# Reordered loads, shift sums, squares and gate loads in an eight-core hybrid decoder layer

**Trace summary.** How to read it: one execution, slowest core, us unless ns; L and a number is a source line. 1 busy time by engine, 2 the same in 40 slices (tenths; PEclk the granted TensorE clock), 3 DMA queues, 4 the chain that set the end, 5 groups by cost and what they waited for, 6 DMA issues and landing times.

```text
span 292.5 us, 5286 instructions; the slowest of 8 cores (289.7 to 292.5 us)
## 1 busy us (share of the span) xinstructions
PE 278.6 (95%) x1906; PEld 249.3 (85%) x1906; DVE 221.6 (76%) x419; ACT 152.6 (52%) x355; POOL 57.2 (20%) x41
## 2 busy tenths in 40 slices
PE   4599999999999999999999999999999997999993
PEld 3488888888988887888889999999999997899992
DVE  0684699895789977879969496898976965757574
ACT  4464343667849888655353263544536353354440
POOL 1000015520000000000000000390953919400001
PEclk9999999999999999999999999999999999999998
DMA  7999999999988952299999999999999999999702
GB/s 160 336 327 333 337 304 315 316 346 335 343 279 272 287 165 75 74 285 310 359 313 312 320 341 337 344 336 313 306 341 337 342 347 302 306 334 347 266 5 72
DMA packets 24800, 83.94 MB, mean 287 GB/s; under 512 B 2884, under 2 KB 3912, under 8 KB 24776
## 3 DMA queue, kind: packets, MB, share of 16 engines
q1 hardware_dynamic: 24480, 83.47, 87.6%
q10 hardware_dynamic: 296, 0.14, 0.2%
HBM read 83.08 MB, written 0.52 MB: 286 GB/s over the span
## 4 chain that ended last, share of the span: by engine, by line
PE 62%; DMA 26%; DVE 7%; issue 2%; SPq 1%; POOL 0%; ACT 0%; ACTq 0%; DVEq 0%
DMA ring<-w 23%; PE ps L1255 22%; PE ps L1231 12%; PE ps L1518 8%; PE ps L1271 4%; PE ps L1272 4%; PE ps L1273 4%; PE ps L1363 3%; DVE ring L862 3%; DMA head<-head 3%; PE ps L1529 2%; PE ps L1348 1%; DVE w_lo L869 1%; DVE shift_sum L890 1%; PE ps L1491 1%
## 5 line engine op out<-in xcount | busy, mean ns | idle before, releaser
L862 DVE SCALAR_TENSOR_TENSOR ring<-ring,c_row 128x1024 f32<-128x1024 f32 x34 | 41.2, 1222 | 11.0 <-DMA ring<-w 11.0
L1271 PE MATMUL ps<-w_hi,x_hi 128*128 128x512 f32 x120 | 48.0, 400 | 0.0
L1272 PE MATMUL ps<-w_lo,x_hi 128*128 128x512 f32 x120 | 46.9, 391 | 0.0
L1273 PE MATMUL ps<-w_hi,x_lo 128*128 128x512 f32 x120 | 46.9, 390 | 0.0
L812 ACT ACTIVATE cgate<-ps,params 128x128 f32<-128x128 f32 x22 | 10.0, 456 | 47.0 <-PE ps L1255 43.1
L534 POOL TENSOR_TENSOR key_slot<-key_slot,c_act 128x1024 f32<-128x1024 f32 x4 | 7.7, 1915 | 131.2 <-DMA key_slot<-w 131.2
L1255 PEld LDWEIGHTS ps<-h,value_slot 128*128 128x128 f32 x256 | 29.9, 190 | 0.5
L1255 PE MATMUL ps<-h,value_slot 128*128 128x132 f32 x256 | 30.3, 276 | 0.0
L1172 DVE SCALAR_TENSOR_TENSOR cgate<-ps,params,cgate 128x128 f32<-128x128 f32 x44 | 15.4, 350 | 19.6 <-ACT cgate L812 18.8
L1273 PEld LDWEIGHTS ps<-w_hi,x_lo 128*128 128x128 f32 x120 | 22.6, 188 | 4.9
L1271 PEld LDWEIGHTS ps<-w_hi,x_hi 128*128 128x128 f32 x120 | 22.6, 188 | 4.2
(11 more groups left out here) (187 smaller groups left out, 574.9 us busy)
## 6 DMA issues: line engine op xcount, KB each, us to landing
ring<-w SPq DMA_DIRECT2D x52, 512.0 KB, 13.1
key_slot<-w SPq DMA_DIRECT2D x32, 512.0 KB, 19.0
value_slot<-w SPq DMA_DIRECT2D x32, 512.0 KB, 18.7
w_slab<-w SPq DMA_DIRECT2D x14, 512.0 KB, 11.0
w_raw<-w SPq DMA_DIRECT2D x7, 512.0 KB, 13.2
ring<-xr SPq DMA_DIRECT2D x7, 512.0 KB, 11.1
xj<-xj SPq DMA_DIRECT2D x8, 256.0 KB, 12.1
x_raw<-xb SPq DMA_DIRECT2D x4, 512.0 KB, 11.5
```

The source lines that it names most:

```text
L862: v_.scalar_tensor_tensor(out=src, in0=src, scalar=1.0, in1=c_row[:, :], op0=ALU.mult, op1=ALU.mult, accum_out=mod_sum[:, n:n + 1]).then_i ...
L1271: t_.matmul(dst, hi, w_hi[:, k, :], start=(k == 0), stop=False)
L1272: t_.matmul(dst, hi, w_lo[:, k, :], start=False, stop=False)
L1273: return t_.matmul(dst, lo, w_hi[:, k, :], start=False, stop=(k == KT - 1))
```

**Old kernel.**

| | before |
|---|---|
| time, median of 3 (lowest to highest) | 293.59 us (293.53 to 296.68) |
| the profiled execution's own time, and its span | 294.42 us, 292.5 us |
| spans of the eight cores | 289.7 to 292.5 us |
| granted TensorE clock, lowest and highest core | 0.990, 1.000 |
| busy: TensorE matmul, VectorE, ScalarE, GpSimd | 95%, 76%, 52%, 20% |
| DMA | 83.94 MB, mean 287 GB/s |
| the first input weights' two halves (256 KB each), issue to landing | 7.6 us |
| TensorE busy, 12 to 40 us / 40 to 86 us / 180 to 224 us / 224 to 250 us | 27.92 / 45.63 / 44.00 / 24.44 us |
| DMA share and rate, 250 to 275 us, and 275 to 292 us | 1.00, 332 GB/s; 0.18, 63 GB/s |

**Task.**

```python
c_act = silu(c)
shift1, scale1, gate1, shift2, scale2, gate2 = split(c_act @ ada_w + ada_b, 6)
h = rmsnorm(x, norm1_g) * (1 + scale1) + shift1
u, q, k, v = split(h @ w_in, [512, 1024, 1536])
y_pool = pool_mixer(u)                      # trailing means over 2, 4, 8, 16 rows, then a map per group
o = stick_breaking_attention(rms(q), rms(k), v)     # 8 heads of 64, strictly causal
x = x + gate1 * (concat(y_pool, rms(o)) @ w_out)
h2 = rmsnorm(x, norm2_g) * (1 + scale2) + shift2
gate, val = split(causal_conv3(h2 @ w_up), 2)       # 2 x 2816 channels
x = x + gate2 * ((silu(gate) * val) @ w_down)
```

**Patch.** It makes these edits.

- The small `head` tensor (9 KB: the bias of scale1, the norm's gain and the q and k gains) is loaded by SyncE ahead of its stream and no longer as the second load of ScalarE's queue.
- The chunks of ada_w for shift1 come one chunk of input weights later in the stream, and their sums and products move accordingly; `par` is loaded after input chunk 5 and not 3.
- The own squares are summed over the eight channel tiles by three additions and no longer by one strided reduction, one sum and product earlier.
- On TensorE the two `shift_row` products stand between queries 3 and 4 and no longer ahead of the queries; on ScalarE `query_squares` and `query_rstd` come ahead of `row_rstd(3)` and `row_rstd(4)`.
- `ada_sum(16)` leaves its place ahead of `padded_queries` and comes behind the first two `mixed_queries`, as the first of two; sum 18, which was the second, opens step 0.
- The quarters of gate2 are loaded after steps 7, 10, 14 and 17 (before: 4, 7, 10, 13) and used in steps 10, 13, 17 and 20 (before: 8, 11, 14, 17).
- Of the eight squared x2 tiles GpSimd adds the second and third to the first; TensorE waits for that and then sums six tiles, not eight.

```diff
--- before.py
+++ after.py
@@ -69,15 +69,15 @@
 POOL_IN = 5
 DOWN_LAG = 2
 
-SUMS_AHEAD = range(17, 19)
-SUMS_IN = tuple(tuple(range(a, b)) for a, b in ((19, 20), (20, 21), (21, 22), (22, 24), (24, 26), (26, 26), (26, 29), (29, 31), (31, 36)))
+SUMS_AHEAD = range(16, 18)
+SUMS_IN = tuple(tuple(range(a, b)) for a, b in ((18, 20), (20, 21), (21, 22), (22, 24), (24, 26), (26, 26), (26, 29), (29, 31), (31, 36)))
 LAST_SUMS = (range(36, 39), range(39, 40))
 FIRST_OF_MORE = 20
-ADA_FIRST = (0, 1, 2, 3, 4, 5, 8, 6, 9, 7, 10, 11, 12, 13, 14, 15)
+ADA_FIRST = (0, 1, 2, 3, 4, 5, 6, 8, 7, 9, 10, 11, 12, 13, 14, 15)
 ADA_NTH = {**{n: i + 1 for i, n in enumerate(ADA_FIRST)}, **{n: n + 1 for n in range(len(ADA_FIRST), 5 * KT)}}
 
-GATE2_AFTER = {4: 0, 7: 1, 10: 2, 13: 3}
-GATE2_IN = {8: 0, 11: 1, 14: 2, 17: 3}
+GATE2_AFTER = {7: 0, 10: 1, 14: 2, 17: 3}
+GATE2_IN = {10: 0, 13: 1, 17: 2, 20: 3}
 
 FIRST = (("c", KT), ("ident", P))
 SPREAD = 4
@@ -113,8 +113,8 @@
 
     s = []
     for k in range(KT):
-        s += [("ada", k), ("xj", k), ("w", k)] + ([("ada", k + 4)] if k >= 4 else [])
-    s += [("x", 4), ("ada", 12), ("xr", 0), ("ada", 13), ("xo", 0), ("ada", 14), ("xr", 1), ("ada", 15)]
+        s += [("ada", k), ("xj", k), ("w", k)] + ([("ada", k + 3)] if k >= 5 else [])
+    s += [("ada", 11), ("x", 4), ("ada", 12), ("xr", 0), ("ada", 13), ("xo", 0), ("ada", 14), ("xr", 1), ("ada", 15)]
     s += [("q", j) for j in range(KT // 2)] + [("xr", 2), ("xr", 3), ("u", 0), ("xr", 4), ("u", 1), ("x", 5), ("u", 2), ("u", 3)]
     s += [("ada", 16), ("ada", 17), ("ada", 18), ("x", 6), ("xr", 5), ("ada", 19), ("ada", 20), ("x", 7), ("xr", 6), ("ada", 21), ("ada", 22), ("xr", 7)]
     for n in range(23, 5 * KT):
@@ -308,9 +308,9 @@
         s_pool, s_pooled, s_y, s_mixp = (sem("pool_step"), sem("pooled_ready"), sem("pool_map_in_psum"),
                                          sem("pool_mix_ready"))
         s_osq, s_oms, s_orstd, s_mixo = sem("o_squared"), sem("o_mean_squares"), sem("o_rstd"), sem("o_mix_ready")
-        s_proj, s_x2, s_sq2, s_ms2, s_rstd2, s_h2a, s_h2 = (
+        s_proj, s_x2, s_sq2, s_ms2, s_rstd2, s_h2a, s_h2, s_sq2sum = (
             sem("out_proj_in_psum"), sem("x2_ready"), sem("x2_squared"), sem("x2_mean_squares"), sem("x2_rstd"),
-            sem("h2_scaled"), sem("h2_ready"))
+            sem("h2_scaled"), sem("h2_ready"), sem("first_x2_squares_summed"))
         s_xturn, s_xrows = sem("x2_turned"), sem("x2_rows_ready")
         s_gate, s_val = sem("gate_in_psum"), sem("val_in_psum")
         s_cbase, s_ctap, s_conv = sem("conv_base_ready"), sem("conv_tap_added"), sem("conv_ready")
@@ -434,6 +434,7 @@
                 j = slot_of[chunk]
                 sp.dma_start(ring[j][:, :], w[len(W_STREAM) + TILES.index(chunk)]).then_inc(s_ring[j], 16)
 
+            sp.dma_start(head_sb[:, :], head).then_inc(s_head, 16)
             n_w = 0
             for chunk in STREAM:
                 kind, n = chunk
@@ -465,7 +466,7 @@
                     else:
                         sp.dma_start(w_raw[:, n, :], w[n_w]).then_inc(s_slab[n], 16)
                     n_w += 1
-                    if n == 3:
+                    if n == 5:
                         sp.dma_start(par_sb[:, :], par).then_inc(s_par, 16)
                     continue
                 if kind == "tiles":
@@ -556,6 +557,12 @@
             for n in range(KT):
                 shift_of(n)
 
+            pool.wait_ge(s_sq2, 3)
+            for m in (1, 2):
+                if m == 2:
+                    pool.wait_ge(s_sq2sum, 1)
+                g_.tensor_tensor(sq2[:, 0:Q], sq2[:, 0:Q], sq2[:, Q * m:Q * m + Q], ALU.add).then_inc(s_sq2sum, 1)
+
             pool.wait_ge(s_cact, 1)
 
             pool.wait_ge(s_h2, KT)
@@ -570,7 +577,6 @@
         def _(act):
             a_ = nc.scalar
             a_.dma_start(c_one[0:P:P // SPREAD, :], c1).then_inc(s_c1, 16)
-            a_.dma_start(head_sb[:, :], head).then_inc(s_head, 16)
             act.preload_act_table_set("silu_and_others")
             act.wait_ge(s_cps, 1)
             a_.activation(c_row[:, :].rearrange("p (q n) -> p q n", q=SPREAD), ps[:, JOINT:JOINT + SPREAD, 0:D // SPREAD],
@@ -752,10 +758,10 @@
             row_rstd(2)
             key_squares(1)
             key_rstd(1)
+            query_squares()
             row_rstd(3)
-            query_squares()
+            query_rstd()
             row_rstd(4)
-            query_rstd()
             x_high(5)
             key_cols(0)
             for t in range(STEPS):
@@ -1049,18 +1055,21 @@
                     ada_sum(k + 1)
                 if k > 1:
                     w_low(k)
-                if k >= 4:
-                    ada_sum(KT + k - 4)
                 if k >= 5:
-                    shift_product(k - 5)
+                    ada_sum(KT + k - 5)
+                if k >= 6:
+                    shift_product(k - 6)
             x_low(4)
-            for k in range(4, 7):
+            for k in range(3, 6):
                 ada_sum(KT + k)
                 shift_product(k - 1)
             dve.wait_ge(s_sq, 1)
-            v_.tensor_reduce(sq_sum[:, :], sq[:, :, :].rearrange("p k t -> p t k"), AXIS.X, ALU.add).then_inc(s_sqsum, 1)
-            ada_sum(15)
-            shift_product(6)
+            for n in (4, 2):
+                chained(v_.tensor_tensor(sq[:, 0:n, :], sq[:, 0:n, :], sq[:, n:2 * n, :], ALU.add))
+            v_.tensor_tensor(sq_sum[:, :], sq[:, 0, :], sq[:, 1, :], ALU.add).then_inc(s_sqsum, 1)
+            for k in range(6, KT):
+                ada_sum(KT + k)
+                shift_product(k - 1)
             shift_product(7)
             dve.wait_ge(s_rstd, 1)
             v_.tensor_tensor(h_own[:, :, :], x_own[:, :, :], bc(rstd_own[:, :], [P, KT, OWN], 1),
@@ -1079,7 +1088,6 @@
             value_rows(2)
             key_rows(3)
             value_rows(3)
-            ada_sum(16)
             padded_queries()
             dve.wait_ge(s_qpad, 4)
             mixed_queries(0)
@@ -1427,10 +1435,11 @@
             own_mean_squares()
             for k in range(KT):
                 values(4, k)
-            shift_row(0)
-            shift_row(1)
             for k in range(KT):
                 queries(k)
+                if k == 3:
+                    shift_row(0)
+                    shift_row(1)
             pe.wait_ge(s_vraw, 4)
             pooled_input(0)
             query_means()
@@ -1480,8 +1489,10 @@
             pe.wait_ge(s_mixo, PAIRS)
             for m in range(KT):
                 project(m, (GROUPS + 2, GROUPS + 3)).then_inc(s_proj, 1)
-            for m in range(KT):
-                pe.wait_ge(s_sq2, m + 1)
+            pe.wait_ge(s_sq2sum, 2)
+            for m in (0, *range(3, KT)):
+                if m:
+                    pe.wait_ge(s_sq2, m + 1)
                 mm = t_.matmul(ps[:, Z0 + 2, 0:Q], ones[:, :], sq2[:, Q * m:Q * m + Q], start=(m == 0), stop=(m == KT - 1))
             mm.then_inc(s_ms2, 1)
```

**After the run.** The edit cost 0.78% of the run time.

| | before | after |
|---|---|---|
| time, median of 7 (lowest to highest) | 294.06 us (293.53 to 296.68) | 296.17 us (296.03 to 298.61) |
| ratio, 95% interval | | 1.0078 (1.0040 to 1.0116) |
| profiled execution's own time, its longest span | 294.42 us, 292.5 us (core 4) | 296.17 us, 294.2 us (core 1) |
| spans of the eight cores | 289.7 to 292.5 us | 291.0 to 294.2 us |

The kernel became slower by 0.8%; 290.7 us was predicted, in a range up to 292.6 us. The prediction counted its 2.9 us from 293.59 us, the median of three executions; seven gave 294.06 us.

A forecast was written before the change was run, and what follows sets the result against it. TensorE was taken to set the end, busy back to back from about 17 us. The terms -1.3 - 0.6 - 1.6 + 0.6 = -2.9 us, counted from 293.59 us, gave 290.7 us, range 288.9 to 292.6 us.

The forecast's parts named there:

- The start: First key matmul on TensorE: with head loaded first, it starts near 10.8 us and not 12.08 us, 1.3 us gained.
- kept afterwards: TensorE after its first matmuls: the 1.3 us gained at the beginning was claimed to last, as VectorE's splits run ahead.
- VectorE's lead of 4 us: Early stage: VectorE's splits were said to be about 4 us ahead of TensorE, the reason given for keeping 1.3 us.
- Queries: TensorE's wait for q_mix behind sum 16: the sum moves behind, the query squares come earlier, 0.6 us gained.
- Gate loads: TensorE's wait for a ring tile at 244 us: goes with gate2's last quarter four steps later, 1.6 us gained.
- Second norm: Sum of the squared x2 tiles: GpSimd's additions at 0.45 to 0.6 us each make it ready 0.6 us later.
- The way to a slower kernel that was named: GpSimd additions over 1.5 us each, late gate2 quarters stalling steps 17 to 21: 294.1 us; slower by over 1% given 0.04.

**Why the prediction was wrong.**

The kernel was predicted at 290.7 us, 2.9 us less than the 293.59 us then known of the kernel before; that kernel's median of seven is 294.06 us, and the changed one took 296.17 us, 0.8% more (ratio 1.0078, 1.0040 to 1.0116). **The main cause is the new place of the two shift-row products on TensorE, behind four of the eight query steps.** With them alone put back ahead of the queries the changed kernel took 0.9998 (0.9971 to 1.0024) of the time of the kernel before, so the whole loss was gone; the stretch from the own mean squares to the first scores shrank by 2.1 us in every core (24.0 to 21.9 us), and the median core's average span from 292.5 to 290.3 us. With this part alone in the kernel before (and the query squares moved on ScalarE as in the change), that stretch grew to 25.18 us, from 22.81 us in the trace of the kernel before and from 23.50 and 24.02 us in two other kernels with the shift rows in their old place; the time ratio of that kernel, 1.0033 (0.9982 to 1.0084), is too wide to count.

- **What the prediction left out.** It put the new place of the shift rows at nothing, without a reason: it said of this stretch only that the query squares come earlier and that a modulation sum moves. The change puts 3.5 us of queries ahead of the shift rows, and everything that follows hangs on them: in the slowest core ScalarE copied shift_b at 74.7 us, VectorE had been idle for 6.72 us until then, and from there key rows, their squares and sums and the value rows fill both queues up to the first padded queries at 85.1 us. TensorE waits 1.2 us at the query means and 0.5 us for q_mix in every core. The earlier place of the query squares in ScalarE's program could not help, since the instructions ahead of them came late. The Trainium skill says of this, on the page "Perfetto Trace Analysis", section "Tensor Engine Instruction (MATMUL, LD_WEIGHTS)", that "ACT/DVE/GPSIMD are strict FIFO"; the traces agree, as the query squares started at 81.60 us, right after the work ahead of them.
- **The start: 1.3 us gained and "kept afterwards".** The first half was right and too small: the first weight matmul came 1.83 us earlier (11.45 to 9.62 us), as the first input weights took 6.5 us to land and not the 7.6 us that the sum used. "Kept" failed. VectorE's lead of 4 us was the wrong thing to check; what binds TensorE at 57 us is the copy of key block 0 out of PSUM, whose bank key block 4 needs; it stands in ScalarE's program behind the own squares, which wait for x_own. That load does not come earlier with the start: the first key copy was at 56.21 us before and at 56.28 us after. TensorE reached the own mean squares at 62.6 to 64.2 us (medians of the cores) in the four traces with the earlier start and the old order of copies, and at 62.6 to 63.3 us in the three without it. The head tensor's move alone gave a ratio of 1.0008 (0.9975 to 1.0040). With the copy of key block 0 put ahead of the own squares in the changed kernel, the wait went, TensorE was at the own mean squares at 60.58 us and the ratio was 0.9994 (0.9973 to 1.0015). This too took the whole loss away, but as a gain that the kernel before did not have either, since it waited up to 2.05 us at the same place.
- **The granted clock.** The wait for x_own reached 2.7 us, and behind it the two slowest cores of the profiled execution (294.2 and 294.1 us) had a granted clock of 0.87 between 53 and 66 us, where all others had 1.00: part of it at the lower level, 1.2 GHz, with matmul starts 0.43 us apart and not 0.23 us. From the wait's end to the own mean squares such a core took 7.1 us and another 5.5 us. It adds to the slowest core, but it is not the main cause: the slowest core with 1.00 there took 293.7 us, 0.5 us less, and with the shift rows back three cores had the lower clock still and the loss was gone.
- **Queries: 0.6 us less by moving sum 16**, a modulation sum on VectorE, behind the queries that TensorE waits for (q_mix). That wait shrank, but the sum of 1.2 us was only pushed into the attention steps, where VectorE is as much on the path: that stretch grew from 74.82 to 75.95 us. With the sums put back in the changed kernel it was 74.83 us, and the stretch up to the first scores grew from 6.48 to 7.61 us. With the shift rows in their old place and the sums moved, the way from the own mean squares to the attention output's mean took 97.9 us, and 97.8 us in the median core before. The term is about 0 and not -0.6 us. The step that failed is that work moved off one wait was taken to be free behind it.
- **Gate loads: 1.6 us less.** Right in its mechanism, too large in size. The wait for a ring tile went and none came at steps 17 to 21, but only one core of eight had 1.6 us of it, the slowest one of the profiled execution, from whose row the term was taken. The moved gate loads alone gave a ratio of 0.9966 (0.9940 to 0.9991), about -1.0 us, while in the one trace of each kernel the median core gained 0.1 us in the feed-forward part.
- **Second norm: 0.6 us more.** The additions took 1.0 us together, within the estimate of 0.45 to 0.6 us each, and TensorE waited 0.2 us for them in five cores and 0.38 to 0.95 us in the other three. In those five, two matmuls fewer pay for it: from the mean of the attention output's squares to the first down product they took 24.56 us, and all cores 24.50 us before. In the other three it was 24.7 to 25.3 us. There the x2 tiles came late, behind a late chunk of ada_w, as they did in the core that the prediction was read from; that core was at 24.50 us all the same. For such cores the term of 0.6 us was of the right size (0.2 to 0.8 us), for the others it is 0.1 us. It falls on slow cores: with the shift rows put back, the slowest core waited 1.6 us for the additions.
- **The way to a slower kernel that was named**, GpSimd at 1.5 us per addition and late gate2 quarters, did not come; the loss came another way, which the prediction did not name.

In sum: -2.9 us was forecast. In place of -1.3 us for the start stands about 0, in place of -0.6 us for the queries 0 for the sums and +2.1 us for the shift rows, in place of -1.6 us about -1.0 us, and in place of +0.6 us between 0.1 and 0.8 us, by the core; that is +1.2 to +1.9 us by these pieces. Measured were +2.1 us in the medians and +0.8% in the ratio, 2.3 us with an interval of 1.2 to 3.4 us. Adding up pieces from different kernels is an estimate, as they need not add. What stays open is how much of the rest is the lowered clock behind the longer wait: no experiment took that away and left the shift rows where the change put them, other than the one with the key copy first, which also kept the start's gain. With the shift rows back the median core was 1.0 us ahead of the kernel before (290.3 against 291.3 us on average) and the slowest only 0.2 us (292.4 against 292.6 us), which suggests that something besides the shift rows spreads the cores; the lowered clock and the second norm's waits would both do that, and their shares were not measured.

**What to carry to other kernels.**

An engine that starts earlier keeps its lead only up to the next load that did not move; follow the chain from the gain to the first wait that hangs on another queue, through the order of the copying engine's program too, before booking it. Before a short product is moved behind longer ones on a saturated engine, ask what the other engines' programs have standing right behind its result: here 1.0 us of shift rows held up 10 us of work on two engines. And a sum moved out of a wait is only gained if the place it goes to has slack.

**What the runs showed of the hardware.**

A short wait can cost more than the time waited: here another 1.6 us by the clock, behind waits of 2.2 and 2.7 us. Busy time and clock of two cores of the kernel after, in the same stretch (us; busy time and count of each engine; then PEclk, DMA share, GB/s), core 1 with a wait of 2.73 us and core 5 with one of 2.56 us:

```profile
53.00:66.00 13.00, 10.27 (x40) 8.08 (x39) 11.56 (x17) 7.46 (x17) 6.38 (x5) 0.87 1.01 338
```

```profile
53.00:66.00 13.00, 10.44 (x47) 8.36 (x46) 12.25 (x15) 9.26 (x21) 6.28 (x5) 1.00 1.00 335
```

Core 1 got through 40 matmuls and core 5 through 47. So waits of nearly the same length lowered the clock in one core and not in the other. The Trainium skill, page "TensorE: Matmul & The Clock Gate", section "What's actually happening", puts it this way: "the default state is throttled, and activity releases the throttle". The rows agree in that the clock fell behind idle time here; before the change, with waits of 0 to 2.05 us at this place, all eight cores show 1.00. No length of the wait divides the cases: with sums 16 to 18 put back, waits of 1.97 us in two cores were followed by a lower clock (0.87 in this stretch), and in the kernel after one of 2.56 us was not. It happens elsewhere too: with the head tensor's move alone, one core waited 1.9 us for q_mix, had 0.86 between 86 and 98 us, and took 76.38 us from the first scores to the attention output's mean, where the other seven took 74.8 us.
